# Merge gates from undivided fp32 operands instead of three fp32r products

**Profiler page.** The page is one execution under the profiler, slowest core; times in us unless marked ns, Lnnn a source line. Parts: engine busy times, 40 slices in busy tenths (PEclk is TensorE's granted clock), DMA queues, the critical chain, the costliest instruction groups (busy, mean ns, idle before and its releaser), DMA issues.

```text
span 1444.2 us, 24320 instructions
## 1 busy us (share of the span) xinstructions
PE 1299.8 (90%) x9977; PEld 722.7 (50%) x9977; DVE 530.4 (37%) x1059; ACT 364.7 (25%) x647; POOL 233.8 (16%) x202
## 2 busy tenths in 40 slices
PE   7978989997999999999888989879998999889986
PEld 6978878886889833333333333223332333333332
DVE  6757675753456513223221322123221222213223
ACT  4554646556354411001000100001000110001001
POOL 2773564635440100000000000000000000000000
PEclk9999999998999999999999999999999999999999
DMA  6532313221269899999999999999999999999994
GB/s 180 159 105 88 91 61 88 74 76 60 62 226 369 305 386 404 413 423 426 427 426 424 424 428 425 425 423 425 426 427 424 424 427 426 427 423 426 427 423 177
DMA packets 92283, 457.73 MB, mean 317 GB/s; under 512 B 7451, under 2 KB 57731, under 8 KB 59411
## 3 DMA queue, kind: packets, MB, share of 16 engines
q1 hardware_dynamic: 91984, 456.13, 78.4%
q10 hardware_dynamic: 195, 0.05, 0.0%
HBM read 455.12 MB, written 1.05 MB: 316 GB/s over the span
## 4 chain that ended last, share of the span: by engine, by line
DMA 43%; PE 42%; DVE 6%; POOL 3%; ACT 3%; issue 2%; SPq 0%; PEldq 0%; DVEq 0%; POOLq 0%; ACTq 0%
DMA w1s<-in_expert_w_dram 42%; PE pair L2293 14%; PE pair L1787 5%; PE bank L2336 4%; PE bank L1787 4%; POOL w_lo L713 2%; DVE mT L1412 1%; DMA wring<-in_w_in_dram 1%; PE bank L2256 1%; DVE u L1234 1%; PE bank L2289 1%; PE pair L1935 1%; DVE u L1228 1%; PE bank L1935 1%; ACT w_hi L791 1%
## 5 line engine op out<-in xcount | busy, mean ns | idle before, releaser
L2293 PE MATMUL pair<-w1s,xg 128*64 128x512 f32 x2048 | 481.1, 604 | 74.5 <-DMA w1s<-in_expert_w_dram 65.5
L2293 PEld LDWEIGHTS pair<-w1s,xg 128*64 128x64 f32 x2048 | 140.3, 137 | 353.4 <-issue 253.7
L2336 PE MATMUL bank<-w2s,actT 128*64 128x512 f32 x1024 | 226.7, 595 | 0.0
L713 POOL TENSOR_TENSOR w_lo<-wring,w_hi 128x512 fp32r<-128x512 f32 (+1 forms) x128 | 170.5, 1365 | 105.2 <-ACT w_hi L791 105.1
L1640 DVE TENSOR_SCALAR ehot<-headones,same 128x128 fp32r<-128x128 f32 x33 | 9.5, 287 | 391.9 <-PE pair L2293 391.9
L2336 PEld LDWEIGHTS bank<-w2s,actT 128*64 128x64 f32 x1024 | 70.8, 137 | 139.7 <-issue 139.7
L1094 ACT ACTIVATE work<-work 128x512 f32<-128x512 f32 x32 | 20.2, 633 | 452.1 <-DVE work L1661 452.1
L1686 DVE TENSOR_TENSOR xs<-xs,pair 128x512 f32<-128x512 f32 x126 | 80.7, 682 | 117.3 <-PE pair L2379 114.1
L1103 ACT ACTIVATE eo_hi<-bank,slot_gate 128x512 fp32r<-128x512 f32 x32 | 22.0, 688 | 284.5 <-PE bank L2336 284.5
L1651 DVE SCALAR_TENSOR_TENSOR eo_lo<-bank,slot_gate,eo_hi 128x512 fp32r<-128x512 f32 x32 | 24.0, 751 | 188.6 <-ACT eo_hi L1103 188.6
L1787 PE MATMUL pair<-hT_hi,w_lo 128*128 128x256 f32 x232 | 68.0, 293 | 9.5 <-POOL w_lo L713 9.5
(11 more groups left out here) (513 smaller groups left out, 1959.8 us busy)
## 6 DMA issues: line engine op xcount, KB each, us to landing
w1s<-in_expert_w_dram SPq DMA_DIRECT2D x128, 2048.0 KB, 25.0
w2s<-in_expert_w_dram SPq DMA_DIRECT2D x124, 1024.0 KB, 23.2
wring<-in_w_in_dram SPq DMA_DIRECT2D x29, 1024.0 KB, 5.4
wring<-in_w_in_dram SPq DMA_DIRECT2D x8, 512.0 KB, 4.7
wring<-in_w_branch_a_dram SPq DMA_DIRECT2D x4, 1024.0 KB, 7.3
wring<-in_w_branch_b_dram SPq DMA_DIRECT2D x4, 1024.0 KB, 5.8
wring<-in_w_out_dram SPq DMA_DIRECT2D x4, 1024.0 KB, 7.3
w2s<-in_expert_w_dram SPq DMA_DIRECT2D x2, 2048.0 KB, 9.9
```

Source lines behind the costliest of these rows:

```text
L713: pool.tensor_tensor(lo[:, k:k + 2, :], slot[:, k:k + 2, :], hi[:, k:k + 2, :].bitcast(F32), ALU.subtract).then_inc(w_lo_ready, 1)
L2293: last = pe.matmul(banks[1 + j // 2][64 * (j % 2):64 * (j % 2) + 64, :], x[:, k, :], w1s[:, k, 512 * j:512 * j + 512], start=False, stop=( ...
L2336: last = pe.matmul(banks[5][64 * dh:64 * dh + 64, :], actT[:, 2 * q + b, 64 * half:64 * half + 64], w2[:, f, 512 * dh:512 * dh + 512], sta ...
```

**Timings so far.**

| | before |
|---|---|
| median of 3 runs | 1443.47 us (1443.19 to 1446.22) |
| profiled execution, its own time | 1446.22 us |
| span of its trace | 1444.2 us |
| PE / DVE / ACT / POOL busy | 90% / 37% / 25% / 16% |
| chain that ended last | DMA 43%, PE 42%, DVE 6%, POOL 3%, ACT 3%, issue 2% |
| of it, DMA `w1s` (expert weights) | 42% |
| HBM read | 455.12 MB |

**Task.**

```python
h = rms_norm(x, norm_mix_g)
z = h @ w_in                                  # 1024 x 8464
z_gla, z_rwkv, z_gate = split(z)
y_a = gla_branch(z_gla, ...)                  # chunked recurrence
y_b = rwkv7_branch(z_rwkv, ...)               # recurrence
g_a, g_b = split(sigmoid(z_gate))             # 1024 each
merged = g_a * (y_a @ w_branch_a) + g_b * (y_b @ w_branch_b)
x = x + merged @ w_out
x = x + moe_ffn(rms_norm(x, norm_ffn_g), ...) # top 4 of 32 experts
out = rms_norm(x, norm_final_g)
```

**Change tried.** The blocks of the gates (`ga`, `gb`) are no longer split. Their k-step is one matmul of the fp32 slot of the ring and an fp32 `hT`, which two `join` operations, one on GpSimd and one on VectorE, make in place from `hT_hi + hT_lo` once the last split block is through. ScalarE writes all gate tiles straight to `gates`, which now lies on the space of `w_hi`; the four tiles set aside in `yA` and `yB` and their copies are gone. The filler is spread anew: rounds 0 to 2 as before, round 3 with 74 k-steps between its links and 16 behind them (82 and 8 before). `x` is loaded again two blocks earlier and waits for the joins, since `hT_hi` lies on `xs`. The first expert's slabs come in another order, and the biases behind the last four of them instead of ahead. At the start the transposed parameters (`par`) take a bank of the recurrence's four, and fifteen small VectorE operations (`bits_apart(range(2, 7))`) stand ahead of the low halves of `h`.

```diff
--- before.py
+++ after.py
@@ -60,7 +60,7 @@
     (16, 41, 4, 4, 4, 2, 5, 5, 5, 5, 5, 6, 8, 8, 8, 8, 6, 6, 4, 0, 0),
     (0, 0, 4, 4, 4, 2, 5, 5, 5, 5, 5, 6, 8, 8, 8, 8, 6, 6, 4, 0, 0),
     (0, 0, 4, 4, 4, 2, 5, 5, 5, 5, 5, 6, 0, 6, 8, 8, 6, 6, 4, 0, 0),
-    (0, 0, 4, 4, 4, 2, 5, 5, 5, 5, 5, 4, 4, 4, 5, 5, 4, 5, 6, 6, 8),
+    (0, 0, 3, 3, 3, 2, 4, 4, 4, 4, 4, 4, 4, 4, 5, 5, 4, 5, 6, 6, 16),
 )
 VECTOR_SPLITS = (("rk", 0), ("rv", 0))
 
@@ -108,9 +108,7 @@
         low.add(name)
         order.append(name)
 
-    order.extend([("hT", 0), ("hT", 1)])
-    z(("par",))
-    order.extend([("hT", 2), ("hT", 3)])
+    order.extend([("hT", 0), ("hT", 1), ("par",), ("hT", 2), ("hT", 3)])
 
     def ranks(it):
         order.extend([("lw", it), ("la", it), ("lg", it), ("gl", it)])
@@ -266,7 +264,7 @@
         w_lo = over_next("w_lo", [P, WRING, KD, 256])
         wring = sb("wring", [P, WRING, KD, 256])
         w_hi = over_next("w_hi", [P, 2, KD, 256])
-        sb("w_hi_space", [P, 16, T])
+        gates = sb("gates", [P, 16, T])
         gates_end = nc.sbuf_base
         y_lo = over_next("y_lo", [P, 2, KD, T])
         yA = sb("yA", [P, KD, T])
@@ -295,8 +293,6 @@
         u = sb("u", [P, 4, T])
         uv = sb("uv", [P, 2, 2, T])
         gg = sb("gg", [P, 2, 2, T])
-        with nc.sbuf_tensor("gates", [P, 16, T], F32) as gates:
-            pass
         sgw = sb("sgw", [P, 2, T])
         aa = sb("aa", [P, 2, T])
         cc = sb("cc", [P, 2, T])
@@ -406,8 +402,7 @@
         x_in, rows_in, lora_in, late_in = sem("x_in"), sem("rows_in"), sem("lora_in"), sem("late_in")
         w_in_ready = [sem(f"weights_in{s}") for s in range(WRING)]
         w_lo_by_vector = sem("w_lo_by_vector")
-        hi_ready, w_hi_ready, w_lo_ready = sem("hi_ready"), sem("w_hi_ready"), sem("w_lo_ready")
-        gates_moved = sem("gates_moved")
+        hi_ready, w_hi_ready, w_lo_ready, whole = sem("hi_ready"), sem("w_hi_ready"), sem("w_lo_ready"), sem("whole")
         dve_step, act_step, pool_step = sem("dve_step"), sem("act_step"), sem("pool_step")
         raw_consts, consts_ready = sem("raw_consts"), sem("consts_ready")
         ident_ready, bon_ready = sem("ident_ready"), sem("bon_ready")
@@ -482,10 +477,7 @@
                 return {"wa": ("ba", 2 * it + 1), "wb": ("bb", 2 * it + 1), "wo": ("out", it, NT - 1)}[kind]
             return ("z", kind, it, 0 if kind == "lr" else 1)
 
-        split_blocks = block_index[("wa", 0)]
-        set_aside = [tile for point in POINTS for tile, _, stop in PIECES[ITERS - 2, point] if stop == KD and tile[0] in GATES]
-        aside = [y[:, KD - 2 + j, :] for y in (yA, yB) for j in range(2)]
-        assert set_aside == [(kind, 0, j) for kind in GATES for j in range(2)]
+        split_blocks = block_index[("ga", 0)]
 
         def await_lo(eng, n, k):
 
@@ -493,6 +485,12 @@
                 eng.wait_ge(w_lo_by_vector, KD // 2 * VECTOR_SPLITS.index(blocks[n]) + k // 2 + 1)
             else:
                 eng.wait_ge(w_lo_ready, KD // 2 * sum(b not in VECTOR_SPLITS for b in blocks[:n]) + k // 2 + 1)
+
+        def join(eng, half):
+
+            await_filled(eng, ("z", "og", ITERS - 1, 1))
+            k = slice(KD // 2 * half, KD // 2 * half + KD // 2)
+            eng.tensor_tensor(hT[:, k, :], hT_lo[:, k, :].bitcast(F32), hT_hi[:, k, :].bitcast(F32), ALU.add).then_inc(whole, 1)
 
         def w_parts(n):
 
@@ -555,13 +553,14 @@
                     sp.dma_start(w2d[:, k, :], w2v[bass.ds(e, 1), :, k, :].rearrange("a p c -> (a p) c")).then_inc(w2_in[k], 16)
 
             first_spread = block_index[("wb", 1)]
-            slabs_after = dict(zip(range(first_spread, len(blocks)), ((0,), (), (1,), (), (2,), (), (5, 6), (), (3, 4, 7))))
+            slabs_after = dict(zip(range(first_spread, len(blocks)), ((0,), (), (1,), (), (2,), (), (3,), (), (4, 5, 6, 7))))
 
             for n, (kind, it) in enumerate(blocks):
                 if n >= WRING:
 
                     await_filled(sp, last_tile(*blocks[n - WRING]))
-                if (kind, it) == ("wa", 1):
+                if (kind, it) == ("wa", 0):
+                    sp.wait_ge(whole, 2)
                     sp.dma_start(xs[:, :, :], x[0].rearrange("(a p) d -> p a d", p=P)).then_inc(x_in, 16)
                 dst = wring[:, n % WRING]
                 ready = w_in_ready[n % WRING]
@@ -578,22 +577,20 @@
                 if n == first_spread:
                     sp.wait_ge(yA_ready, ITERS)
                     sp.wait_ge(yB_ready, ITERS)
-                if (kind, it) == ("wo", 3):
-
-                    b1v = expert_b1[0].rearrange("e (b h c) -> h e b c", b=2, h=2)
-                    b2v = expert_b2[0].rearrange("e (h c) -> h e c", h=2)
-                    for part in range(4):
-                        r = slice(E * part, E * part + E)
-                        sp.dma_start(b_raw[r, 0:2, :], b1v[part // 2]).then_inc(bias_in, 16)
-                        sp.dma_start(b_raw[r, 2, :], b2v[part // 2]).then_inc(bias_in, 16)
                 for slab in slabs_after.get(n, ()):
-                    if slab == 3:
-                        sp.wait_ge(merged_lo_ready, KD)
                     load_slab(0, slab)
                 if n == first_spread + 1:
                     sp.dma_start(rw[:, :, :], router_w[0].rearrange("(k p) e -> p k e", p=P)).then_inc(late_in, 16)
                     sp.dma_start(rb[:, :], router_b.broadcast_to([P, E])).then_inc(late_in, 16)
                     sp.dma_start(ffn_g[:, :], norm_ffn_g.broadcast_to([P, D])).then_inc(late_in, 16)
+                if (kind, it) == ("wo", 3):
+
+                    b1v = expert_b1[0].rearrange("e (b h c) -> h e b c", b=2, h=2)
+                    b2v = expert_b2[0].rearrange("e (h c) -> h e c", h=2)
+                    for n in range(4):
+                        r = slice(E * n, E * n + E)
+                        sp.dma_start(b_raw[r, 0:2, :], b1v[n // 2]).then_inc(bias_in, 16)
+                        sp.dma_start(b_raw[r, 2, :], b2v[n // 2]).then_inc(bias_in, 16)
                 if n == 1:
                     sp.dma_start(w2a2[0:64, :], rwkv_w2[0]).then_inc(lora_in, 16)
                     sp.dma_start(w2a2[64:128, :], rwkv_a2[0]).then_inc(lora_in, 16)
@@ -728,30 +725,15 @@
                 if it + 1 < ITERS:
                     inverses_start(it + 1)
                 if it + 2 == ITERS:
-                    for kind in GATES:
-                        split_lo(kind, 0)
+                    join(pool, 0)
                 for kind in ("rr", "rv", "qk"):
                     split_lo(kind, it + 2)
-                if it + 1 == ITERS:
-                    split_lo("ga", 2)
-                    split_lo("gb", 2)
-                    split_lo("ga", 3)
                 gla_end(it)
                 split_lo("gv", it + 2)
-                if it + 2 == ITERS:
-                    for kind in GATES:
-                        split_lo(kind, 1)
-                if it + 1 == ITERS:
-                    split_lo("gb", 3)
                 rwkv_end(it)
                 if it + 1 < ITERS:
                     pool.wait_ge(yB_ready, it + 1)
                     bonus(it + 1)
-                if it + 2 == ITERS:
-                    pool.wait_ge(prepared, ITERS)
-                    for n, (kind, y) in enumerate(zip(GATES, (yA, yB))):
-                        await_drained(pool, ("z", kind, 0, 1))
-                        pool.tensor_copy(gates[:, KD * n:KD * n + 2, :], y[:, KD - 2:KD, :]).then_inc(gates_moved, 1)
 
             pool.wait_ge(late_in, 3 * 16)
             pool.tensor_tensor(rw[:, :, :], rw[:, :, :], ffn_col[:, :].unsqueeze(2).broadcast_to([P, KD, E]),
@@ -870,9 +852,7 @@
                     drains(act.activation(og[:, par, j, :], z, ACT.Copy), name)
                 else:
                     at = (0 if kind == "ga" else KD) + 2 * it + j
-                    tile = (kind, it, j)
-                    dst = aside[set_aside.index(tile)] if tile in set_aside else gates[:, at, :]
-                    drains(act.activation(dst, z, ACT.Sigmoid), name)
+                    drains(act.activation(gates[:, at, :], z, ACT.Sigmoid), name)
                 if name == last_tile(kind, it):
                     split_hi(block_index[(kind, it)] + 2)
 
@@ -1186,6 +1166,7 @@
             await_filled(dve, ("par",))
             link(dve.tensor_copy(ffn_col[:, :], view(("par",), NROWS)[:, R_FFN:R_FFN + KD]))
             drains(dve.tensor_copy(pcol[:, :], view(("par",), NROWS)), ("par",))
+            bits_apart(range(2, 7))
             for c in range(KD // 2):
                 name = ("hT", c)
                 await_filled(dve, name)
@@ -1198,7 +1179,6 @@
                         link(ins)
                     else:
                         drains(ins, name)
-            bits_apart(range(2, 7))
 
             def split_lo(kind, it):
 
@@ -1428,6 +1408,8 @@
                 state(it, 0)
                 if n:
                     key_rstds(n)
+                if it + 2 == ITERS:
+                    join(dve, 1)
```

(18 more changed lines are left out.)

**Effect.** New time over old: 1.0068, so slower.

| | before | after |
|---|---|---|
| median | 1444.85 us (1443.19 to 1446.38, 4 runs) | 1454.66 us (1454.07 to 1455.47, 4 runs) |
| ratio to before | | 1.0068, 95% interval 1.0051 to 1.0086 |
| span of the profiled execution | 1444.2 us | 1450.2 us |
| PE / DVE / ACT / POOL busy | 90% / 37% / 25% / 16% | 90% / 37% / 24% / 13% |

The account below looks back on a forecast made before the run. TensorE, busy nine tenths of the first 420 us, was taken to set the pace there. Terms of -12 (product), -8.5 (wait), +1.5 (joins), +3 (start) and +1 (biases) gave -15, so 1428 us, range 1419 to 1438.

Parts of the forecast that it names:

- The price of the product: Gates' k-steps: one plain fp32 product at 0.28 us replaces three fp32r products at 0.40 us; 12 us saved over 128 k-steps.
- The biases: Loads of the expert biases: they now queue behind 4 MB of slabs, costing 1 us.
- The start: Kernel start: fifteen small VectorE operations ahead of the low halves of h, and one transpose waiting for a bank, cost 3 us.
- The wait for a low half: Round 2: TensorE's 7.3 us wait for GpSimd's low half goes, with the lower clock behind it; 8.5 us saved.
- The joins: Joining the two halves of h on GpSimd holds up VectorE once, with little for TensorE to cover with; 1.5 us lost.
- The stage of the experts passes everything on: Stage behind the first 420 us: keeps its work, so the first stage's gain or loss arrives at the end in full.
- The path to a slower kernel: Rounds bound by copies, shorter filler becoming waits, start, join and biases costing 5 us and more: 1449 us; slower's chance 0.04.

**Why the prediction was wrong.**

The change was forecast to save 15 us, to 1428 us, and took 9.8 us more, 1454.7 against 1444.9 us. The main cause has two parts of like size, each shown by a run that put it back alone: the biases of the experts, issued behind 4 MB of expert weights, cost 8.3 us, and the plain fp32 products of the gates cost 9.9 us more than three fp32r products (the type whose products the kernel before uses) with the same waits. A third, the late start, cost 6.5 us by the medians and 4.5 us by the traces. Together they are 24.7 us; with all three put back in one kernel it took 1430.95 us, 23.7 us less than the changed kernel and 14.3 us less than the kernel before in the same series (1445.24 us). The kernels with three fp32r products measure the time of the product only: they leave the gates' weights out and split nothing.

**The price of the product: wrong, and of the wrong sign.** The prediction read that an fp32 product takes 0.28 us, from four records of another fp32 group that took 1.13 us, and counted 12 us saved. This is the step that failed first. Those four records were two products: the loop behind that row issues two matmuls, of 128 x 128 by 256 columns, and each fp32 matmul leaves two records. The changed kernel shows it without doubt, 256 records for 128 k-steps, 0.222 us each and 0.444 us a k-step, where three fp32r products take 0.371 us in the same place. With the three fp32r products put in its place the kernel took 1444.73 us instead of 1454.66. So the term was +10 us and not -12 us, and this error of 22 us by itself turned a forecast gain of 15 us into a loss. The Trainium skill, in "FP8 and Floating Point Precision", section "TensorE Precision Notes", says that true fp32 takes four passes through the array. By that rule one fp32 product costs more than three fp32r products if each of those is one pass; the trace agrees, as 0.444 us is 3.6 times the 0.124 us of one fp32r product.

**The biases: seen, and sized at 1 us instead of 8.3.** The prediction named the order of the transfers but took for its price only a little lateness. The path was in the trace of the kernel before: VectorE joins the biases between two additions to the residual stream, behind a copy of them by ScalarE. Before the change the last transfer of the biases was issued at 474.55 us and, at the median of 4.8 to 4.9 us to landing, was there some 3 us before ScalarE took it at 482.39 us (an estimate from these figures), so only that much delay was free. After the change, issued behind the slabs, they took 12.3 to 12.5 us to land and came 7.1 us too late for ScalarE; VectorE stood 8.1 us, and TensorE 4.0 us. The granted clock then was 0.58 in the 19 us behind the wait, against 0.89 in the same work before, which took 16 us. The delay to the last sums of squares and the slower stretch behind them are both part of the cost. With the biases ahead of the slabs in the changed kernel it took 1446.36 us; with them behind the slabs in the kernel before that one took 1454.6 us instead of 1444.7.

**The start: right in kind, sized at 3 us and measured at 6.5 by the medians (4.5 by the traces).** With the old start put back alone the changed kernel took 1448.14 us instead of 1454.66. Fifteen small VectorE operations were taken at their length of before, 3.6 us. They took 7.5 us, as four of them ran beside GpSimd's splits and took 1.2 us each instead of 0.2. The Trainium skill, in "SBUF — State Buffer", section "SBUF: two separate sides", says that VectorE operations in a two-port mode or with two SBUF inputs and GpSimd share one pair of ports under an exclusive lock, so that the loser waits for the whole instruction. The trace agrees in that the small operations, whose operands lie in SBUF, were slow only while GpSimd's four large splits ran (11.9 to 16.9 us), one for one and each for about the 1.26 us of such a split, while the low halves of `h`, with one operand from PSUM, took 2.04 us for four beside GpSimd's splits in the kernel before and the same 2.04 us behind them in the changed one. Two of the four slow operations have two inputs; the other two have one, and whether those ran in a two-port mode the trace does not show. The bank was the other part: the last transposes of `h` waited 8.7 us for it, so ScalarE and VectorE could not finish `h` meanwhile. How the cost divides between the two parts no run shows. The products of the projections began 6.2 us later; by the next block the distance was 3.5 us, as they ran at a mean granted clock of 1.00 instead of 0.82.

**The wait for a low half: right in kind, too large by itself.** The prediction counted 8.5 us for a 7.3 us wait of TensorE and the low clock behind it. Taken away alone, by splitting that block earlier in the kernel before, it gave 4.4 us (ratio 0.9958, 0.994 to 0.9976): a new wait of 1.9 us for ScalarE took part of its place, and some of the rest was lost behind the mixers. The prediction put nothing down for what else the change gained once no gate block was split. With the three costs put back, the stretch from the load of round 3's q/k block to that of the first block of `w_out`, which holds all the gates' products, took 200.7 us instead of 215.6: TensorE idled 10.6 us less, the 7.3 us included, and was busy 4.3 us less for the same number of records, at a mean granted clock of 1.00 instead of 0.97. So 14.9 us were gained there, and the wait that was foreseen is worth 5.8 us of them; which of the other waits went by which part of the change no run shows.

**The joins: no wait seen.** They were counted with 1.5 us. GpSimd's took 2.35 us, VectorE's 1.17 us; both were through at 306.7 us, and the first of the gates' products began at 311.0 us without a wait. Their price by itself was not measured.

**The stage of the experts passes everything on: right; the stretch ahead of it does not.** From the first slab of expert 1 to the end the two traces have 938.7 and 939.1 us, and the kernels of the experiments 937.9 to 940.0 us. Between the mixers and that slab, though, the biases cost what they did, and the low half split earlier lost 2 us of its 5.8.

**The path to a slower kernel: another one.** The prediction gave 1449 us if shorter filler only turned into waits. That did not happen: the longest wait of TensorE between 250 and 425 us fell from 7.3 to 1.6 us, and the time was lost in the product, at the start and at the biases.

**What to carry to other kernels.**

Before a price is read from a row, divide the row's count by the number of instructions in the source: an fp32 matmul left two records here, each nearly twice as long as that of an fp32r one, and so cost more than three fp32r products. A small transfer on which a serial path waits has to be issued ahead of the large ones that nobody needs yet; its own few kilobytes say nothing about its delay. And a part of a change that looks like tidying, here an order of loads and an order of small operations at the start, is to be priced with the same care as the part that the change is about: by the medians these two cost 14.8 us of the 24.7.

**What the runs showed of the hardware that was not expected.**

- A 128 x 128 by 256 matmul on fp32 operands appeared as two records of 0.222 us; one fp32r product of that shape took 0.124 us (48 in 5.94 us).
- Transfers of 64 and 128 KB took about 5 us to land when issued ahead of the slabs and 12.3 to 12.5 us behind 4 MB of them (medians of before and after); at 425 GB/s, the rate of the steady stream, 4 MB take about 10 us.
- VectorE operations on 128 x 64 elements took 1.15 to 1.22 us instead of 0.2 while GpSimd ran 128 x 512 operations of 1.26 us beside them.
- A 4.0 us wait of TensorE in the router's stretch was followed by 19 us at a mean granted clock of 0.58, most of it at 1.2 GHz. In the changed kernel with the biases put first, where the longest wait there was 1.1 us, the same work took 16.8 us at 0.80, and in the kernel before 16.0 us at 0.89.
